# Hybrid decoder step on eight cores: inputs split without their norm, and a key unit ahead of each two query units

### What is the reference?

```python
def rmsnorm(x, g, eps=RMS_EPS):
    xf = x.astype(jnp.float32)
    y = xf * lax.rsqrt(jnp.mean(xf * xf, axis=-1, keepdims=True) + eps)
    return (y * g.astype(jnp.float32)).astype(x.dtype)

def diff_qkv(u, w_qkv):
    b, t, _ = u.shape
    q, k, v = jnp.split(u @ w_qkv, 3, axis=-1)
    ...
# layer 0
up = rmsnorm(hp, mix_norm[i])
us = rmsnorm(hs, mix_norm[i])
q, k, v = diff_qkv(up, w_qkv[a])
...
qs, kn, vn = diff_qkv(us, w_qkv[a])
```

### What does the change do?

The split of x into a high and a low part is made from x times the gain, for all 280 tokens, with no norm. The rates come later, from a sum of squares that is placed behind the second query unit, and are applied where a projection leaves PSUM: at the queries' folded eviction, at the keys' eviction (both now on VectorE), and on GpSimd for the values that go out. A key unit stands ahead of each two query units. The stream's order and the look-ahead of the splits follow.

```diff
-KEYS_BEHIND = {U_Q + j: i for i, j in enumerate(range(QU // 2, QU))}
-EARLY = len(KEYS_BEHIND)
+EARLY = QU // 2
...
-    yield "ahead", 0
-    yield "ahead", 0
-    key = None
     for what, n in walk("q"):
+        j = n[2] - U_Q if what == "unit" else None
+        if what == "unit" and j % 2 == 0:
+            for k in range(2):
+                yield "half", (j // 2, k)
+                yield "ahead", 0
+        if j == 2:
+            yield "x_rates", 0
         yield what, n
         if what == "unit":
             for k in range(2):
                 yield "ahead", 0
-            key = KEYS_BEHIND.get(n[2])
-
-        if key is not None and not (what == "unit" and n[2] == BLOCKS[n[0]][-1][0]):
-            for k in range(2):
-                yield "half", (key, k)
-                yield "ahead", 0
-            yield "kv_out", key
-            if key == 0:
-                yield "rate", 0
-            key = None
+        if j == 1:
+            yield "x_sum", 0
+        elif j == 2:
+            yield "rate", 0
+            yield "kv_out", 0
+            yield "kv_out", 1
+        elif j == 3:
+            yield "lam", 0
+        elif what == "unit" and j % 2 == 0 and j > 2:
+            yield "kv_out", j // 2
     yield "strips", 0
...
-AHEAD = itertools.count(2)
+AHEAD = itertools.count(SPLIT)
...
-            wait_free(pool, ("mean", "kv"))
-            for g in range(4):
-                others = x[:, KG * g:KG * g + KG, R0:KEYS]
-                pool.tensor_tensor(others, others, rate_q[:, R0:KEYS].unsqueeze(1).broadcast_to([P, KG, KEYS - R0]),
-                                   ALU.mult).then_inc(kv_xn, 1)
-            for g in range(4):
-                at = slice(KG * g, KG * g + KG)
-                pool.wait_ge(kv_hi, g + 1)
-                pool.tensor_tensor(xlo[:, at, :], x[:, at, :], xhi[:, at, :].bitcast(F32), ALU.subtract)\
-                    .then_inc(kv_ready, 1)
...
+            pool.tensor_tensor(v_own[:, :, :], v_own[:, :, :],
+                               rate_x[:, 0:R0].unsqueeze(1).broadcast_to([P, DC, R0]), ALU.mult).then_inc(v_scaled, 1)
+            pool.wait_ge(v_scaled, 1)
...
+            act.wait_ge(gains_full, 16)
             for g in range(4):
                 act.wait_ge(x_full[g], 16)
-                at = slice(KG * g, KG * g + KG)
-                act.activation(xsq[:, at, :], x[:, at, :], ACT.Square).then_inc(squared, 1)
-            root("q", R0, rate_q, ms_q)
+                for c in range(KG * g, KG * g + KG):
+                    inst = act.activation(xhi[:, c, :], x[:, c, :], ACT.Copy, scale=gains[:, c:c + 1])
+                inst.then_inc(kv_hi, 1)
+            split_hi(("w", U_KV))
+            act.wait_ge(kv_hi, 4)
+            act.activation(xq[:, :, 0:R0], xhi[:, :, 0:R0], ACT.Copy).then_inc(xq_hi, 1)
+            split_hi(("w", U_Q))
             for g in range(4):
-                if g < 2:
-                    split_hi(("w", 0), (g,))
-                at = slice(KG * g, KG * g + KG)
-                act.wait_ge(xn_set, g + 1)
-                act.activation(xq[:, at, 0:R0], x[:, at, 0:R0], ACT.Copy).then_inc(x_hi, 1)
-
+                act.activation(xsq[g][:, :, :], x[:, KG * g:KG * g + KG, :], ACT.Square).then_inc(x_squared, 1)
...
-                    if n[2] == U_Q:
-                        root("kv", KEYS - R0, rate_q[:, R0:KEYS], ms_q[:, R0:KEYS])
-                        wait_full(act, ("lam", 0))
-                        act.activation(lam_exp_of, ps[7][:, 0:2], ACT.Exp).then_inc(free[7], 1)
-                    elif 0 <= g < 4:
-
-                        at = slice(KG * g, KG * g + KG)
-                        act.wait_ge(kv_xn, g + 1)
-                        act.activation(xhi[:, at, :], x[:, at, :], ACT.Copy).then_inc(kv_hi, 1)
+                if what == "x_rates":
+                    root("x", KEYS, rate_x, ms_x)
+                elif what == "lam":
+                    wait_full(act, (what, n))
+                    act.activation(lam_exp_of, ps[7][:, 0:2], ACT.Exp).then_inc(free[7], 1)
...
-                elif what == "folded":
-
-                    act.wait_ge(cleared, 1)
-                    src, done = wait_full(act, ("fold", "q", n))
-                    act.activation(qT[:, KG * n:KG * n + KG, 0:R0], fold_view(TURN["fold", "q", n][0], R0, 0, KG),
-                                   ACT.Copy, scale=float(DH) ** -0.5).then_inc(done, 1)
...
-                elif what == "kv_out":
-                    act.wait_ge(half_used, halves_n(("w", U_KV + n), 1))
-                    act.activation(kT[:, n, :], ps[n % 2][:, 0:KEYS], ACT.Copy).then_inc(kv_out, 1)
...
-                steps.did(dve.tensor_scalar(hT[0][:, at, :], x[:, at, 0:R0], 1.0, None, ALU.mult))
-                dve.wait_ge(squared, g + 1)
-                steps.settle()
+                dve.wait_ge(kv_hi, g + 1)
                 for c in range(KG * g, KG * g + KG):
-                    inst = dve.tensor_scalar(x[:, c, :], x[:, c, :], gains[:, c:c + 1], None, ALU.mult)
-                steps.did(inst)
-
-
-            def x_lo(g):
-                at = slice(KG * g, KG * g + KG)
-                dve.wait_ge(x_hi, g + 1)
-                dve.tensor_tensor(xq[:, at, R0:2 * R0], x[:, at, 0:R0], xq[:, at, 0:R0].bitcast(F32),
-                                  ALU.subtract).then_inc(x_ready, 1)
-
-            steps.settle()
-            rates("q", ("mean", "q"), R0, D, RMS_EPS, (ms_q, rate_q, newton_q))
-            for g in range(4):
-                own = x[:, KG * g:KG * g + KG, 0:R0]
-                dve.tensor_tensor(own, own, rate_q[:, 0:R0].unsqueeze(1).broadcast_to([P, KG, R0]), ALU.mult)\
-                    .then_inc(xn_set, 1)
-                if g < 2:
-                    split_lo(("w", 0), (g,))
-                if g:
-                    x_lo(g - 1)
-            x_lo(3)
-
-            def between():
-
-                rates("kv", ("mean", "kv"), KEYS - R0, D, RMS_EPS, [t[:, R0:KEYS] for t in (ms_q, rate_q, newton_q)])
-
-                wait_free(dve, ("lam", 0))
-                steps.did(dve.tensor_scalar(lam, lam_exp_of[:, 0:1], lam_exp_of[:, 1:2], LAM0, ALU.subtract, ALU.add))
-
-                dve.wait_ge(ids_full, 16)
-                dve.wait_ge(consts_full, 16)
-                dve.tensor_scalar(rows_of_page[:, :], ids[:, :], float(PAGE), lane, ALU.mult, ALU.add)\
-                    .then_inc(ids_set, 1)
-                steps.settle()
-                steps.did(dve.tensor_scalar(sign_s, sel[:, 1:2], lam, sel[:, 0:1], ALU.mult, ALU.add))
-                steps.did(dve.tensor_scalar(sign_p, sel[:, 3:4], lam, sel[:, 2:3], ALU.mult, ALU.add))
-                steps.settle()
-
+                    inst = dve.scalar_tensor_tensor(out=xlo[:, c, :], in0=x[:, c, :], scalar=gains[:, c:c + 1],
+                                                    in1=xhi[:, c, :].bitcast(F32), op0=ALU.mult, op1=ALU.subtract)
+                inst.then_inc(kv_ready, 1)
+            split_lo(("w", U_KV))
+            dve.wait_ge(kv_ready, 4)
+            dve.tensor_scalar(xq[:, :, R0:2 * R0], xlo[:, :, 0:R0].bitcast(F32), 1.0, None, ALU.mult).then_inc(xq_lo, 1)
+            split_lo(("w", U_Q))
+            steps.did(dve.tensor_scalar(hT[0][:, :, :], x[:, :, 0:R0], 1.0, None, ALU.mult))
+            for g in (0, 2):
+                dve.wait_ge(x_squared, g + 2)
+                dve.tensor_tensor(xsq[g][:, :, :], xsq[g][:, :, :], xsq[g + 1][:, :, :], ALU.add).then_inc(x_added, 1)
 
             def attention(what, n):
-                if what == "unit" and n[2] == U_Q:
-                    between()
+                if what == "x_rates":
+                    rates("x", ("x_sum", 0), KEYS, D, RMS_EPS, (ms_x, rate_x, newton_x))
+                elif what == "lam":
+
+                    wait_free(dve, (what, n))
+                    steps.did(dve.tensor_scalar(lam, lam_exp_of[:, 0:1], lam_exp_of[:, 1:2], LAM0, ALU.subtract,
+                                                ALU.add))
+                    dve.wait_ge(ids_full, 16)
+                    dve.wait_ge(consts_full, 16)
+                    dve.tensor_scalar(rows_of_page[:, :], ids[:, :], float(PAGE), lane, ALU.mult, ALU.add)\
+                        .then_inc(ids_set, 1)
+                    steps.settle()
+                    steps.did(dve.tensor_scalar(sign_s, sel[:, 1:2], lam, sel[:, 0:1], ALU.mult, ALU.add))
+                    steps.did(dve.tensor_scalar(sign_p, sel[:, 3:4], lam, sel[:, 2:3], ALU.mult, ALU.add))
+                    steps.settle()
+                elif what == "kv_out":
+                    dve.wait_ge(half_used, halves_n(("w", U_KV + n), 1))
+                    dve.tensor_tensor(kT[:, n, :], ps[n % 2][:, 0:KEYS], rate_x[:, 0:KEYS], ALU.mult)\
+                        .then_inc(kv_out, 1)
+                elif what == "folded":
+
+                    dve.wait_ge(cleared, 1)
+                    src, done = wait_full(dve, ("fold", "q", n))
+                    dve.scalar_tensor_tensor(
```

(119 more changed lines are left out.)

### Where does the old version spend its time?

One profiled execution on the slowest core, in us unless ns is written; L12 is line 12 of the kernel. 1 busy time (PEld: TensorE's weight loads), 2 busy tenths in 40 slices (PEclk: granted clock), 3 DMA queues, 4 the chain that ended last, 5 costly groups with the idle time before them and its releaser, 6 DMA issues.

```text
span 1287.8 us, 18481 instructions; the slowest of 8 cores (1270.8 to 1287.8 us)
## 1 busy us (share of the span) xinstructions
PE 1059.6 (82%) x5686; PEld 731.3 (57%) x5686; DVE 966.0 (75%) x1048; ACT 823.9 (64%) x992; POOL 122.9 (10%) x108
## 2 busy tenths in 40 slices
PE   6699999799987899877777777757998777777776
PEld 5499989789985656445444544435544444343333
DVE  6965566388748899777777778777998777777776
ACT  5555444376746688767766766646887666776664
POOL 0601111112100200000100000012000000000000
PEclk9699999899989999999999899978999999999998
DMA  9867687459978999999999999999999999999992
GB/s 284 292 227 237 220 273 245 150 200 309 340 244 272 338 342 336 336 339 340 336 337 338 339 336 340 335 338 311 336 339 335 337 334 337 336 335 337 336 334 90
DMA packets 54253, 390.16 MB, mean 303 GB/s; under 512 B 6208, under 2 KB 6224, under 8 KB 7216
## 3 DMA queue, kind: packets, MB, share of 16 engines
q1 hardware_dynamic: 49072, 354.09, 81.8%
q0 software_dynamic: 4944, 34.85, 8.2%
q10 hardware_dynamic: 144, 0.05, 0.0%
HBM read 387.47 MB, written 1.49 MB: 302 GB/s over the span
## 4 chain that ended last, share of the span: by engine, by line
PE 38%; DMA 34%; DVE 9%; SPq 7%; ACT 6%; issue 5%; POOL 0%; ACTq 0%; DVEq 0%; POOLq 0%
DMA raw<-wgu 18%; PE ps L1454 14%; DMA raw<-wdn 13%; PE ps L1516 8%; SPq L767 7%; DVE low L1063 6%; ACT highs L869 5%; PE ps L1689 4%; DMA raw<-wpool 3%; PE ps L1551 2%; PE ps L1593 2%; PE ps L1664 1%; PE ps L1465 1%; PE ps L1531 1%; PE ps L1431 1%
## 5 line engine op out<-in xcount | busy, mean ns | idle before, releaser
L1063 DVE TENSOR_TENSOR low<-raw,highs 128x1024 fp32r<-128x1024 f32 x700 | 843.7, 1250 | 241.9 <-ACT highs L869 239.2
L869 ACT ACTIVATE highs<-raw 128x1024 fp32r<-128x1024 f32 x700 | 704.6, 1051 | 291.3 <-DMA raw<-wgu 87.9
L1454 PE MATMUL ps<-highs,xs 128*112 128x512 f32 (+1 forms) x784 | 331.0, 422 | 116.0 <-DVE low L1063 93.4
L1454 PE MATMUL ps<-low,xs 128*112 128x512 f32 (+1 forms) x784 | 313.0, 399 | 0.0
L1454 PEld LDWEIGHTS ps<-highs,xs 128*112 128x112 f32 (+1 forms) x784 | 128.7, 164 | 281.3 <-issue 251.4
L1454 PE MATMUL ps<-highs,hid 128*112 128x512 f32 (+1 forms) x352 | 149.1, 424 | 64.0 <-DVE low L1063 63.6
L1454 PEld LDWEIGHTS ps<-low,xs 128*112 128x112 f32 (+1 forms) x784 | 129.9, 166 | 31.6 <-issue 2.1
L1454 PE MATMUL ps<-low,hid 128*112 128x512 f32 (+1 forms) x352 | 141.2, 401 | 0.0
L1454 PEld LDWEIGHTS ps<-highs,hid 128*112 128x112 f32 (+1 forms) x352 | 57.8, 164 | 142.6 <-issue 128.8
L1516 PE MATMUL ps<-xhi,highs 128*128 128x280 f32 x256 | 77.6, 303 | 0.0
L834 POOL TENSOR_TENSOR hid<-hid,hid 128x224 fp32r<-128x224 f32 (+1 forms) x22 | 29.0, 1320 | 504.3 <-ACT hid L1035 504.3
(11 more groups left out here) (175 smaller groups left out, 976.9 us busy)
## 6 DMA issues: line engine op xcount, KB each, us to landing
raw<-wgu SPq DMA_DIRECT2D x176, 1024.0 KB, 33.1
raw<-wdn SPq DMA_DIRECT2D x88, 1024.0 KB, 34.1
raw<-wkv SPq DMA_DIRECT2D x32, 1024.0 KB, 7.5
raw<-wq SPq DMA_DIRECT2D x16, 1024.0 KB, 14.1
raw<-wo SPq DMA_DIRECT2D x16, 1024.0 KB, 10.4
raw<-wpool SPq DMA_DIRECT2D x4, 1024.0 KB, 33.1
x_rows<-x SPq DMA_DIRECT2D x4, 560.0 KB, 7.9
raw<-x_units SPq DMA_DIRECT2D x2, 1024.0 KB, 6.2
```

The costliest lines, as they stand in the source:

```text
L869: act.activation(highs[(n - 1) % SPLIT][:, :], raw[slot][:, HALF * k:HALF * k + HALF], ACT.Copy)\
L1063: dve.tensor_tensor(lo, raw[slot][:, HALF * k:HALF * k + HALF], hi.bitcast(F32), ALU.subtract)\
L1454: mm = pe.matmul(ps[bank][0:2 * r, :], stationary[:, c0 + c, :], w, start=(k == 0 and c == 0 and part == 0), stop=(k == last and c == KG - ...
```

### What were the times without the change?

| | us |
|---|---|
| median of 3 runs | 1279.4 |
| lowest and highest | 1278.55, 1281.33 |
| the profiled execution: its own time | 1289.39 |
| the profiled execution: its span (slowest core) | 1287.8 |
| the spans of the eight cores | 1270.8 to 1287.8 |
| PE, DVE, ACT, POOL busy | 1059.6, 966.0, 823.9, 122.9 |

### What did the forecast say?

Unit order was taken to set the time, with TensorE starved in a DMA-busy ramp. First key matmul at 15 us, 84 us of work and 8 us of gaps gave 107 instead of 133.4: 26 saved, 1254 us, range 1245 to 1267.

### What happened to the run time?

New time over old: 1.0035, so close to no change.

The changed kernel took 1285.8 us (median of 18 runs, 1280.12 to 1304.59) where the kernel before took 1279.53 us: a ratio of 1.0035, 95% interval 1.0021 to 1.0049. It is slower by a third of a per cent, 32 us above the forecast.

A forecast was written before the change was run, and what follows sets the result against it.

The forecast's parts named there:

- The stretch of eight key and eight query units, 65.4 us before, moves as it is.: From 68 to 133.4 us before: its 65.4 us, at 6.17 and 1.85 us a unit, enter the new sum unchanged.
- the 24 units: That stretch's eight key and eight query units plus eight query units; forecast to end at 107 us instead of 133.4.
- About 8 us go to gaps and a low clock at the beginning,: Up to the end of the 24 units: an estimated allowance of about 8 us for gaps and a low starting clock.
- 84 us of work for the 24 units: Sum of the 65.4 us stretch, eight query units (14.8 us) and about 4 us for a sum of squares.
- the way to the other side: Rates, evictions and in-order waits on VectorE starve TensorE at each key unit; about 1283 us; chance of slower 0.03.
- The first key matmul at 15 us.: Kernel's start: x lands at about 8.94 us; with its split and the first weight's, key matmuls start at about 15.
- A key unit and two query units in 9.9 us, balanced against DMA.: In the ramp: three units of TensorE work last 9.9 us against about 9.6 us for 3.1 MB at 326 GB/s.
- GpSimd out of the ramp, evictions on VectorE.: Low parts, 1876 ns beside GpSimd, lose that neighbour; VectorE, with 28 us spare from 68 to 133.4 us, takes evictions.
- The next stretch keeps its length, and the DMA-bound part simply starts earlier.: After the 24 units: TensorE-bound, 105.45 of 106.60 us; from 400 us on DMA, 0.97 busy, starts earlier.

### Why was the prediction wrong?

The forecast was 1254 us, 26 us saved; measured were 1285.8 us and a ratio of 1.0035 to the kernel before on the same occasion, the first one below.

**The main cause.** TensorE's granted clock stood at 0.81 on all eight cores from about 29 to 189 us of the profiled execution, in the stretch that TensorE bounds. Key units took 6.9 us instead of 6.17 and query units 2.1 instead of 1.85. The very same kernel, run on two later occasions where no such stretch occurs in its traces, took 1268.0 and 1265.3 us, 0.9931 and 0.9925 of the kernel before beside it. The difference between the occasions, about 1.04% or 13 us, is of the size of the 13.2 us by which the last key matmul comes earlier (227.2 us against 240.4). The executions of the first occasion say the same among themselves. In the eleven that its ratio is taken from, the cores whose mean clock was 0.947 or more have a median span of 1263.8 us (18 spans), those from 0.926 to 0.947 one of 1273.9 (42), and those below one of 1279.0 (28). In the profiled execution a mean of about 0.94 goes with one stretch at 0.81 and one of about 0.915 with two. The metric is the slowest core, so one pair of cores with a low stretch takes the gain from the whole. This last comparison is across cores, and weaker than the one across occasions. What is shown is what the low clock costs; what starts it is not. No run took it away on the first occasion itself: that the lost 13 us are its work rests on the units' prices in the trace and on the two later occasions.

Point by point:

- **The stretch of eight key and eight query units, 65.4 us before, moves as it is.** This step failed. It took the unit prices of a stretch at a clock of 0.99 to one that lies elsewhere, and the clock did not come with them. That cost about 7 us up to the end of the 24 units (128.4 us against 121.0 for the first matmul on a cache page, which follows them, with and without the low clock) and 6 us more by the last key matmul.
- **About 8 us go to gaps and a low clock at the beginning,** on top of 84 us of work for the 24 units. Mis-sized, even with the clock up. From the first key matmul to the end of the 24 units it took 93.9 us with the rates early (19.2 to 113.1 us), 101.5 with the kernel as it was changed (19.5 to 121.0), and 108.8 on the first occasion (19.6 to 128.4): 10, 17 and 25 us beside the 84. About 2.3 of them are the first key unit, which took 8.5 us instead of 6.17 as TensorE came out of idleness. With the rates put right behind the sum of squares, and nothing else changed, the kernel took 1258.8 us, 0.9856, where the changed kernel beside it had 0.9931: this one wait costs about 9.5 us, and the last key matmul comes 7.8 us earlier without it (219.4 us against 227.2). TensorE stands idle for about 5 us and then runs at 0.50 for a while. The forecast had named in-order waits on VectorE as the way to the other side, at every key unit; it was one wait, at the second.
- **The first key matmul at 15 us.** It came at 19.6: the first weight unit landed at 16.9 us, 13.2 us after its issue, behind x and beside the other units, with the DMA engines 0.87 busy, and the two splits of its first half came behind it. That is 4.6 us more than forecast. The landing was not alone in it: VectorE worked at the low part of x, 6.9 us for all 280 columns, until 17.5 us here, and on a later occasion until 18.1 us, where it and not the landing set the start.
- **A key unit and two query units in 9.9 us, balanced against DMA.** Held at a full clock. With the early rates such a group takes 10.1 us, or 11.0 where the folding of a block of queries lies in it, the 24 units end at 113.1 us where the forecast had 107, and DMA is 0.90 busy.
- **GpSimd out of the ramp, evictions on VectorE.** Held: 1222 ns for a low part where it was 1876, and VectorE is busy 51.10 of 77.30 us up to 128.3 us.
- **The next stretch keeps its length, and the DMA-bound part simply starts earlier.** Held. With the early rates the stretch behind the 24 units took 106.6 us (113.1 to 219.7), as before; the last key matmul comes 19.4 us earlier than in the kernel before (219.4 against 238.8), and the time falls by 1.44%, 18 us.

Of the two halves of the change, the split without norm alone, in the order of before and with the rates early, gave 0.9907; the key unit ahead of each two query units, also with the rates early, gave 0.9864. So the split helps by itself, and the order adds to it; the order alone was not run. Set out in one line, the saving of 26 us on paper became 18 when only the late start and the small gaps were in it, 9 with the wait for the rates, and a loss of 4.5 with the low clock on the first occasion.

### What carries over to other kernels?

Before work is moved to another place or made denser, say what its units cost at the next lower granted clock, and put that case into the range. When a change misses on one occasion, look at the clock of every core before its waits, and run the unchanged pair again, on another chip, before any variant is believed; for the first variants here, operands of zero and early rates, seemed to bear out opposite explanations, and what they shared was an occasion on which the clock stayed up. A norm's rates that are only wanted at the evictions belong ahead of the next splits in an in-order engine's list: one list position was worth 0.75% here.

### What did the runs show of the hardware?

The granted clock has a level of its own at 0.81: window after window of 2.5 us reads it, between 1.00 and the 0.50 of the windows behind an idle TensorE. It costs less than the clock alone would suggest: a key unit took 12% longer (6.89 us against 6.17) and a query unit 14% (2.10 against 1.85), where 1/0.81 would be 23%. On the first occasion it set in some 8 to 10 us after the first key matmul (19.6 us; 1.00 until 27.5, 0.81 from 30), on all eight cores, and was given up at about 189 us although TensorE stayed as busy as before. The kernel before ran key units from 68 to 240 us at 0.99 and 1.00 on that occasion, and the changed kernel ran without the 0.81 on two others, so neither the busy share nor the kind of matmul explains it alone. The Trainium skill, "TensorE: Matmul & The Clock Gate", section "Seeing it yourself", describes a peak-current limiter that takes a whole die to 13/16 of the clock. The level agrees with the 0.81 of the trace; that it is held while the load lasts does not, as it ended near 189 us under the same load. Nor was it always a whole die: in the second low stretch of the profiled execution core 0 was at 0.80 and core 1 at 0.81 from 500 to 620 us, and cores 2 and 3 of the same die at 1.00 and 0.99 (core 0, then core 2):

```profile
500.00:620.00 120.00, 109.37 (x425) 75.41 (x423) 101.25 (x91) 93.62 (x108) 9.30 (x6) 0.80 1.00 336
...
500.00:620.00 120.00, 103.48 (x425) 63.22 (x424) 102.43 (x92) 92.99 (x108) 6.79 (x6) 1.00 1.00 339
```

The section also says that operands of zero do not trip it; no run here shows this either way. The changed kernel with zeros was never beside one whose clock fell, and the kernel before with zeros in its first projections alone had pairs of cores at a mean clock of 0.93 to 0.94, but its low stretches may lie in work on real operands.

A level of 0.50 stands behind idleness, and the profile shows it only in part. An idle spell of 5 us had a tail: behind the wait for the rates the clock was 0.50, and a query unit took 3.68 us and the rates' four matmuls 0.98, where they take 1.85 and 0.34 without the wait. The first key unit, out of 19.5 us without a matmul, ran its first 4.3 us at 0.23 us a matmul instead of 0.13, although the granted clock of that stretch reads 1.00: there the matmuls' spacing tells the clock, and the column does not.
